# Preparing two attentions under the input projection, and joining two preparation stages

## The chip, the cores and the metric

The kernel runs on one core of a Trainium2 chip. The metric is device time in microseconds (us) of one execution. The five engines of the core each run their own instruction stream: TensorE (PE, with its weight loads as PEld), VectorE (DVE), ScalarE (ACT), GpSimd (POOL) and SyncE (SP), which here only issues DMAs. Semaphores order them. Granted clock is the share of TensorE's full clock of 2.4 GHz that it was given; 0.50 is 1.2 GHz.

## What is computed

Two transformer blocks over 512 tokens of width 1024 in float32. The first block has two layers, each a feed-forward network, a mixer, and a second feed-forward network. The change lies in the mixer, which the two layers run once each:

```python
h = rms_norm(x, mix_norm[l])
(sb_q, sb_k, sb_v, mla_cq, mla_ckv, mla_kr, nsa_q, ck, cv, sk, sv, wk, wv,
 nsa_gate, merge_gate) = split(h @ w_in[l])
# latent attention (MLA), 8 heads
q  = (rms_norm(c_q, q_norm) @ w_uq).reshape(B, S, 8, 96)
kv = (rms_norm(c_kv, kv_norm) @ w_ukv).reshape(B, S, 8, 128)   # 64 key columns, 64 value columns
k  = concat(kv[..., :64], broadcast(k_r))                      # 64 + 32 columns
q, k = rms_norm(q, gain_q), rms_norm(k, gain_k)                # then rope on the last 32 columns
# sparse attention (NSA), 8 heads, 2 groups, width 64
q = rope(rms_norm(nsa_q, q_gain)); k_s, k_w = rope(rms_norm(sk | wk, k_gain))
k_cmp = rope(rms_norm(compress(ck), k_gain)); v_cmp = compress(cv)   # gelu MLP over 31 windows of 32 tokens
p_cmp = softmax(q k_cmp)   # 31 compressed keys; used beside the selected and the window attention
```

The second block (gated delta rule, mLSTM, a product-key expert layer that gathers rows from memory) is not touched.

## The kernel before

Each stage is a function with one `nc.Block()`: all engines meet at its end before the next stage starts. A layer of the first block runs, in this order: `ffn`, `in_projection`, `mla_prepare`, `attention("mla")`, `nsa_prepare`, `compressed_attention`, `attention("nsa")`, `attention("stick")`, `merge`, `ffn`. Tokens are cut into `TB = 4` blocks of 128.

**`in_projection` (L528).** Eight steps write the queries and keys of the stick-breaking attention; then `TOK_STEPS = 6` steps write all other projections, token by token, into `m.tok`. Each of the six steps covers `TOK_C = 372` columns of the weights. The weights of a step are loaded by SP (L567) when TensorE is done with the step two before, cast by ScalarE (`split_tok`, L639), and their rest formed by VectorE (L678); only then may TensorE begin. Results leave PSUM through ScalarE (two token blocks, L644) and VectorE (the other two, L683). The six steps are written as loops over `tok_rounds` with two slots. The columns lie in the order given, so the latent vectors `cq` and `ckv`, the queries `nq` and the keys `sk`, `wk` are spread over steps 1 to 5. GpSimd has nothing to do here.

**`mla_prepare` (L721).** SP loads the gains and the two up-projection weights. ScalarE sums squares of the latents, VectorE scales them (L853, L854), TensorE turns them (L801), ScalarE copies them out with the gain (L771). Then, per token block `t`: `up(t)` on TensorE (L813 for the queries, L816 for keys and values), four copies by ScalarE (L787, L788), and a chain of VectorE instructions, each waiting for the one before (`link`): key copy, squares (L866, L868), sums (L867, L869), scale of the queries (L875), gain (L876), rotation (L838, L839, L842). GpSimd does the same scale, gain (L887, L888) and rotation for the keys at the same time. TensorE turns the 16 head tiles (L831) and ScalarE copies them (L778).

**`nsa_prepare` (L1144).** SP loads the small constants and `cmp_w1` (2 MB, L1186). ScalarE squares, VectorE sums (L1272). GpSimd copies `ck` and `cv` doubled (L1325), TensorE turns them (L1226), VectorE adds positions into `windows` (L1287), TensorE multiplies by `w1` (L1233, 32 products) and `w2` (L1239). Queries are scaled and rotated by VectorE and keys by GpSimd, block by block, then turned (L1247, L1252) and copied by ScalarE. Last comes the chain for the compressed keys (L1305 to L1316), whose two turns are L1257.

**`compressed_attention` (L1352).** 32 score products (L1375), a softmax on VectorE and ScalarE (L1413 to L1429), 32 turns (L1385), eight copies by ScalarE (L1397).

Two helpers: `chained(...)` makes each instruction wait for the one before on its engine; `tok(m, name)` is the columns of one projection in `m.tok`.

Of the kernel before, what the change touches and what calls it, by code (L numbers as in the profile page):

```python
# [15 lines left out]
P = 128  # L16
# [269 lines left out]
def ffn(core, m, name, entry, leaving, wi_dram, wo_dram):  # L286
# [40 lines left out]
    with nc.Block() as block:  # L327
# [124 lines left out]
        def _(dve):  # L452
# [40 lines left out]
            def update(c):  # L493
# [14 lines left out]
TOK_SIZES = dict(sb_v=HW, cq=Q_LORA, ckv=KV_LORA, kr=ROPE, nq=HW, ck=KV_W, cv=KV_W, sk=KV_W, sv=KV_W, wk=KV_W,  # L508
                 wv=KV_W, gate=BRANCHES * HEADS)
# [18 lines left out]
def in_projection(core, m, entry, qk_dram, tok_dram):  # L528
# [20 lines left out]
    tok_rounds = TOK_STEPS // SLOTS  # L549
    assert QK_STEPS == 2 * QK_SLOTS  # L550
    HERE = range(2)

    def qk_use(n):

        return n // QK_SLOTS + (0 if n % QK_SLOTS in HERE else 1)

    with nc.Block() as block:
        @block.sync
        def _(sp):
# [6 lines left out]
            def load_tok(r, i):  # L566
                sp.dma_start(tok_raw[i], one(tok_in, r * SLOTS + i)).then_inc(tok_loaded[i], 16)  # L567
# [3 lines left out]
            load_tok(0, 0)  # L571
            for n in range(QK_SLOTS, QK_STEPS):
                sp.wait_ge(qk_done[n % QK_SLOTS], n // QK_SLOTS)
                load_qk(n)
                if n == QK_SLOTS:
                    load_tok(0, 1)
            with sp.Fori(1, tok_rounds) as r:
                for i in range(SLOTS):
                    sp.wait_ge(tok_done[i], r)
                    load_tok(r, i)  # L580
            core.zero_past(sp)

        @block.tensor
        def _(pe):
# [19 lines left out]

            def by_token(r, i, first):
                pe.wait_ge(tok_ready[i], r + 1)
                if first and i == 0:
                    for j in range(QK_SLOTS):
                        pe.wait_ge(qk_copied[j], QK_STEPS // QK_SLOTS)
                if not first:  # L610
                    pe.wait_ge(tok_copied_act[i], r)
                    pe.wait_ge(tok_copied_dve[i], r)
# [8 lines left out]
            for i in range(SLOTS):  # L621
                by_token(0, i, True)
            with pe.Fori(1, tok_rounds) as r:
                for i in range(SLOTS):
                    by_token(r, i, False)

        def tok_out(r, i, t):
            return m.tok[:, t, bass.ds((r * SLOTS + i) * TOK_C, TOK_C)]

        @block.scalar  # L630
        def _(act):
# [5 lines left out]
            def split_tok(r, i):  # L637
                act.wait_ge(tok_loaded[i], r * 16 + 16)
                nc.scalar.copy(tok_hi[i], tok_raw[i]).then_inc(tok_hi_ready[i], 1)  # L639

            def tok_copy(r, i):
                act.wait_ge(tok_done[i], r + 1)
                for t in (0, 1):
                    last = nc.scalar.activation(tok_out(r, i, t), m.bank[:, i * TB + t, 0:TOK_C], ACT.Copy, scale=m.rate_tok[:, t:t + 1])  # L644
                last.then_inc(tok_copied_act[i], 1)

# [4 lines left out]
            split_tok(0, 0)  # L651
            for n in range(QK_SLOTS, QK_STEPS):
                split_qk(n)
                if n == QK_SLOTS:
                    split_tok(0, 1)
            act.wait_ge(by_tok["rate_ready"], 1)
            with act.Fori(0, tok_rounds - 1) as r:
                for i in range(SLOTS):
                    tok_copy(r, i)
                    split_tok(r + 1, i)  # L660
            for i in range(SLOTS):
                tok_copy(tok_rounds - 1, i)

        @block.vector
        def _(dve):
            def split_qk(n):
# [9 lines left out]
            def split_tok(r, i):  # L676
                dve.wait_ge(tok_hi_ready[i], r + 1)
                nc.vector.tensor_tensor(tok_lo[i], tok_raw[i], tok_hi[i], ALU.subtract).then_inc(tok_ready[i], 1)  # L678

            def tok_copy(r, i):  # L680
                dve.wait_ge(tok_done[i], r + 1)
                for t in (2, 3):
                    last = nc.vector.tensor_scalar(tok_out(r, i, t), m.bank[:, i * TB + t, 0:TOK_C], m.rate_tok[:, t:t + 1], None, ALU.mult)  # L683
                last.then_inc(tok_copied_dve[i], 1)

# [5 lines left out]
            split_tok(0, 0)  # L691
            for n in range(1, QK_STEPS):
# [3 lines left out]
                if n == 1:  # L696
                    split_tok(0, 1)
            with dve.Fori(0, tok_rounds - 1) as r:
                for i in range(SLOTS):
                    tok_copy(r, i)  # L700
                    split_tok(r + 1, i)
            for i in range(SLOTS):
                tok_copy(tok_rounds - 1, i)
# [17 lines left out]
def mla_prepare(core, m, uq_dram, ukv_dram, norm_dram, gain_dram):  # L721
# [4 lines left out]
    w_uq = m.w[:, 8192:8192 + 2 * NQ].rearrange("p (k c) -> p k c", k=2)  # L726
    w_ukv = m.w[:, 8192 + 2 * NQ:8192 + 2 * NQ + NKV]
    latent = m.z[:, 4096:4096 + 1536].rearrange("p (t c) -> p t c", t=TB)
    latent_t = m.late[:, 0:1536].rearrange("p (k t) -> p k t", k=3)
    places = (m.z[:, 4096:4096 + 2 * NQ], m.late[:, 1536:1536 + 2 * NQ])  # L730
    q_tok, k_tok = ([place[:, i * NQ:(i + 1) * NQ] for place in places] for i in range(2))
    key_scales = [m.small[:, 240 + 8 * i:248 + 8 * i] for i in range(2)]
    turn = m.z[:, 7168 - 1024:7168 - 1024 + 4 * HEADS * ROPE].rearrange("p (n h c) -> p n h c", n=4, h=HEADS)
    squares = m.square.rearrange("p a b -> p (a b)")
    sums = m.small[:, 0:8]
    head_sums = m.small[:, 8:24]
    gains = m.small[:, 24:27]
    head_gain = m.small[:, 32:32 + 2 * QK_MLA]
    loaded, weights_loaded = core.sem("mla_gains_loaded"), core.sem("mla_weights_loaded")
    squared, root_in, rooted = core.sem("mla_squared"), core.sem("mla_root_in"), core.sem("mla_rooted")  # L740
    latent_ready, turned, latent_copied = (core.sem(f"mla_latent_{n}") for n in ("ready", "turned", "copied"))
# [2923 lines left out]
```

## Time and profile before

| | us |
|---|---|
| three runs, median (lowest to highest) | 5145.88 (5144.67 to 5152.36) |
| the profiled execution, its own time | 5150.86 |
| span of its profile | 5149.0 |
| mean granted clock of TensorE | 0.928 |

The span counts from the first to the last instruction; 1.9 us of the profiled execution's time lie around it. In the rows, times of day are us from the start of the span; a group "x12" stands for twelve instructions.

### The profile page before, as it was taken

What the parts mean: (1) busy time and instruction counts of PE and PEld (TensorE: products, weight loads), DVE (VectorE), ACT (ScalarE), POOL (GpSimd) and SP (SyncE); (2) the same over time, 40 slices, a digit from 0 to 9 for tenths busy, and PEclk for the clock granted to TensorE, in tenths of its full rate; (3) what the DMA queues carried; (4) which work ended last, traced back from release to release, by engine and by line L of the source; (5) the groups of instructions that cost most, each with busy time, mean ns of one, the idle gap of its engine ahead of it and who ended that gap; (6) DMA issues with size and microseconds to landing.
All of it is one profiled execution on the core that took longest, in us unless ns stands there. A gap on an engine that the chain in (4) does not pass through costs nothing. (4 is left out here: it accounts for less than half of the span.)

```text
span 5149.0 us, 55615 instructions
## 1 busy us (share of the span) xinstructions
PE 4347.9 (84%) x19168; PEld 3115.7 (61%) x19168; DVE 2780.1 (54%) x4809; ACT 1393.6 (27%) x2479; POOL 1203.6 (23%) x1281
## 2 busy tenths in 40 slices
PE   7999768999999998778999999697921777777788
PEld 6888555878878878546878877487720222222233
DVE  4433558544434442667444333766589666667632
ACT  3222336332222222345232222332300111111121
POOL 0000213000000000213000000000156777777766
PEclk9999769999999999779999999788965999999999
DMA  3222000322222221001222221000279999999998
GB/s 120 98 82 96 12 18 19 105 90 90 102 86 98 100 87 59 18 1 68 88 91 97 102 79 65 1 1 29 83 288 329 408 407 408 402 407 409 409 374 349
DMA packets 199899, 794.83 MB, mean 154 GB/s; under 512 B 23729, under 2 KB 24241, under 8 KB 186545
## 3 DMA queue, kind: packets, MB, share of 16 engines
q0 software_dynamic: 147456, 536.94, 26.5%
q1 hardware_dynamic: 52272, 255.77, 14.0%
q8 instruction: 90, 1.47, 0.1%
q14 instruction: 81, 0.66, 0.0%
HBM read 790.52 MB, written 2.10 MB: 154 GB/s over the span
## 5 line engine op out<-in xcount | busy, mean ns | idle before, releaser
L109 PE MATMUL bank<-arena_rounded,weights_rounded 128*128 128x512 f32 (+1 forms) x3072 | 1202.6, 391 | 17.1 <-DVE weights_rounded L1633 6.5
L111 PE MATMUL bank<-arena_rounded,weights_rounded 128*128 128x512 f32 (+1 forms) x3072 | 1198.6, 390 | 0.0
L3306 PE MATMUL bank<-arena 128*128 128x512 f32 x1920 | 925.3, 613 | 232.1 <-DMA arena<-peer_v,arena 229.8
L3306 PEld LDWEIGHTS bank<-arena 128*128 128x128 f32 x1920 | 332.9, 189 | 821.8 <-DMA arena<-peer_v,arena 557.0
L110 PE MATMUL bank<-h_t_rounded,weights_rounded 128*128 128x512 f32 x1872 | 729.9, 390 | 0.0
L109 PEld LDWEIGHTS bank<-arena_rounded,weights_rounded 128*128 128x128 f32 x3072 | 577.7, 188 | 143.5 <-issue 9.4
L111 PEld LDWEIGHTS bank<-arena_rounded,weights_rounded 128*128 128x128 f32 x3072 | 577.5, 188 | 124.5
L3258 POOL DMA_INDIRECT weights<-peer_u,arena x512 | 483.8, 945 | 198.3 <-issue 119.8
L3258 POOL DMA_INDIRECT arena<-peer_v,arena x512 | 484.6, 946 | 178.8 <-issue 139.0
L110 PE MATMUL bank<-arena_rounded,weights_rounded 128*128 128x512 f32 (+1 forms) x1200 | 469.3, 391 | 0.0
L3338 ACT ACTIVATE arena<-const_sb,arena 128x128 f32<-128x128 f32 x480 | 189.8, 401 | 894.5 <-PE bank L3306 893.3
L887 POOL TENSOR_TENSOR arena<-arena,small 128x768 f32<-128x768 f32 x8 | 18.0, 2245 | 1768.7 <-DVE small L873 1768.7
L3455 DVE CUSTOM_DVE_ANT_0 weights<-weights,bank 128x1024 f32<-128x1024 f32 x256 | 312.2, 1220 | 167.4 <-DMA weights<-peer_u,arena 163.4
L110 PEld LDWEIGHTS bank<-h_t_rounded,weights_rounded 128*128 128x128 f32 x1872 | 352.0, 188 | 74.1
L3455 DVE CUSTOM_DVE_ANT_0 arena<-weights,bank 128x1024 f32<-128x1024 f32 x256 | 312.1, 1219 | 151.5 <-DMA weights<-peer_u,arena 150.0
L461 DVE TENSOR_TENSOR scratch<-bank,tail 128x512 f32<-128x512 f32 x88 | 60.8, 691 | 398.8 <-PE bank L111 398.8
L474 DVE TENSOR_TENSOR weights_rounded<-weights,weights_rounded 128x1024 fp32r<-128x1024 f32 x88 | 107.1, 1224 | 292.8 <-ACT weights_rounded L424 292.8
L110 PEld LDWEIGHTS bank<-arena_rounded,weights_rounded 128*128 128x128 f32 x1200 | 225.8, 188 | 47.2
L412 ACT CAST weights_rounded<-weights 128x2048 fp32r<-128x2048 f32 x80 | 152.9, 1911 | 297.9 <-PE bank L111 297.9
L2382 POOL TENSOR_TENSOR weights<-scratch 128x2048 f32<-128x2048 f32 x1 | 3.6, 3599 | 939.2 <-POOLq L2137 939.2
L455 DVE TENSOR_TENSOR weights_rounded<-weights,weights_rounded 128x2048 fp32r<-128x2048 f32 x80 | 183.3, 2292 | 31.4 <-ACT weights_rounded L412 31.4
L3294 PE MATMUL bank<-const_sb,h_t 128*128 128x128 f32 x32 | 6.1, 364 | 201.6 <-DVEq L3513 197.9
(490 smaller groups left out, 6152.7 us busy)
## 6 DMA issues: line engine op xcount, KB each, us to landing
weights<-ffn_wi SPq DMA_DIRECT2D x80, 1024.0 KB, 4.8
weights<-ffn_wo SPq DMA_DIRECT2D x88, 512.0 KB, 3.3
weights<-merge_w SPq DMA_DIRECT2D x48, 768.0 KB, 4.1
weights<-w_in_tok SPq DMA_DIRECT2D x12, 1488.0 KB, 6.3
weights<-w_in_fm SPq DMA_DIRECT2D x30, 512.0 KB, 3.2
arena<-ffn_wi SPq DMA_DIRECT2D x8, 1024.0 KB, 8.1
arena<-w_in_qk SPq DMA_DIRECT2D x16, 512.0 KB, 3.5
weights<-w_out SPq DMA_DIRECT2D x16, 512.0 KB, 4.5
```

What stands on the lines that cost most here:

```text
L109: nc.tensor.matmul(out, left[0], right[0], start=start, stop=False)
L110: nc.tensor.matmul(out, left[0], right[1], start=False, stop=False)
L111: return nc.tensor.matmul(out, left[1], right[0], start=False, stop=stop)
L412: nc.scalar.copy(flat(up_hi[i]), up_raw[i]).then_inc(up_hi_ready[i], 1)
L455: nc.vector.tensor_tensor(flat(up_lo[i]), up_raw[i], flat(up_hi[i]), ALU.subtract).then_inc(up_ready[i], 1)
L461: nc.vector.tensor_tensor(scaled_b, m.bank[:, 2 * i + 1, :], m.rate_row, ALU.mult).then_inc(b_scaled[i], 1)
L474: nc.vector.tensor_tensor(down_lo[i], down_raw[i], down_hi[i], ALU.subtract).then_inc(down_ready[i], 1)
L887: link(nc.gpsimd.tensor_tensor(k, k, per_head(key_scales[t % 2], QK_MLA), ALU.mult))
L3258: nc.gpsimd.indirect_dma_start(to[n], None, table, bass.IndirectOffsetOnAxis(ap=index[:, i * N + n:i * N + n + 1], axis=0))\
L3306: last = nc.tensor.matmul(m.bank[:, PE_BANK[t % 2] + b, :], diagonal[:, n, :], row_v[n][:, b * SEQ:(b + 1) * SEQ], start=False, stop=stop)
L3338: nc.scalar.activation(diagonal[:, n, :], m.ident, ACT.Copy, scale=weight).then_inc(diagonal_ready[n], 1)
L3455: v.tensor_tensor_reduce(out=junks[n % 2], in0=row_u[n], in1=wide(H_BANK[t % 2]), scale=1.0, scalar=0.0, op0=ALU.mult, op1=ALU.add, accum_ ...
```

## The change

- `in_projection`: the columns of the weights are put in another order on the host (`cq, ckv, kr, nq, sk, wk, ck, cv, sb_v, ...`). The loops are written out step by step. Behind the copies of steps 1 to 4 ScalarE and VectorE also get the squares, scales and rotation of the NSA queries, and the scaling of the latents, all in the old place of the data. GpSimd forms four tables (gain times cosine or sine), rotates `kr` once for all heads, and scales and rotates `sk` and `wk`. SP also loads the gains, the NSA constants and the two up-projection weights here.
- `mla_prepare`: no DMA, no squares of latents, and nothing on GpSimd. Squares are made by ScalarE; VectorE scales the keys behind the query, from the rotated `kr`. The head gains are applied by ScalarE when it copies the turned heads, and by the tables. The values get a place of their own (`mla_v`), so that three copies replace four.
- `nsa_prepare` and `compressed_attention` are one stage. Its weights `cmp_w1` are loaded under the MLA attention (`fetched=`). Queries and keys are only turned and copied; the doubled copies are made by TensorE, with products of half width that write the upper or the lower 64 partitions. VectorE takes the key copies and half of the last copies.

```diff
-TOK_SIZES = dict(sb_v=HW, cq=Q_LORA, ckv=KV_LORA, kr=ROPE, nq=HW, ck=KV_W, cv=KV_W, sk=KV_W, sv=KV_W, wk=KV_W, ...
+TOK_SIZES = dict(cq=Q_LORA, ckv=KV_LORA, kr=ROPE, nq=HW, sk=KV_W, wk=KV_W, ck=KV_W, cv=KV_W, sb_v=HW, sv=KV_W, wv=KV_W, ...
 # in_projection, SP
+            sp.dma_start(m.nsa_small[:], small_dram...).then_inc(gains_loaded, 16)      # and two more small ones
+            for i in range(QK_SLOTS):
+                sp.wait_ge(qk_done[i], QK_STEPS // QK_SLOTS)
+            sp.dma_start(m.w_uq, ...).then_inc(up_loaded, 16)
+            sp.dma_start(m.w_ukv, ...).then_inc(up_loaded, 16)
 # in_projection, ScalarE
+            for step in range(TOK_STEPS):
+                tok_copy(step)
+                if step + SLOTS < TOK_STEPS:
+                    split_tok(step + SLOTS)
+                if step == 1:
+                    latent_squares()      # 12 squares with sums, wait, root
+                elif step == 2:
+                    query_squares()       # 4 squares of nq, one of sk, each waiting for VectorE's sums; root
+                elif step == 3:
+                    window_squares()
 # in_projection, VectorE
+                if step == 1:
+                    latents()             # mean, reciprocal, 8 scalings
+                elif step == 2:
+                    query_scales()        # 5 sums, mean, wait for the root, reciprocal
+                    dve.wait_ge(tables_ready, 1)
+                    queries(0)            # 4 tensor_tensor of 128x512 each, chained
+                    queries(1)
+                elif step == 3:
+                    window_scales()
+                    queries(2)
+                elif step == 4:
+                    queries(3)
 # in_projection, GpSimd: 6 table products, 4 for kr, then for sk and wk behind scales_ready:
+                link(nc.gpsimd.tensor_tensor(x, x, scale, ALU.mult))
+                for g in range(GROUPS):
+                    link(nc.gpsimd.tensor_tensor(turn_k[:, 0], k, nsa_table[:, 1, 0], ALU.mult))
...
 # mla_prepare, ScalarE per block
+                nc.scalar.copy(q..., m.bank[:, 0:2, 0:384]...)
+                nc.scalar.copy(k[:, :, 0:HD], kv_of(0))
+                nc.scalar.copy(m.mla_v[:, t, :]..., kv_of(1)).then_inc(up_copied, 1)
+                act.wait_ge(up_copied, t + 1)
+                nc.scalar.activation(squares[t % 2][:, 0:NQ], q_tok[t % 2], ACT.Square)
+                nc.scalar.activation(by_head(squares[t % 2][:, NQ:]), k[:, :, 0:HD], ACT.Square).then_inc(squared, 1)
+                act.wait_ge(root_in, t + 1)
+                nc.scalar.activation(head_sums, head_sums, ACT.Sqrt).then_inc(rooted, 1)
+                if t >= 1:
+                    copy_heads(t - 1)
 # mla_prepare, VectorE per block: 2 sums, 2 small, root, 2 small, 1 of 128x768, 3 of 128x256, then the keys:
+                nc.vector.tensor_tensor(k[:, :, 0:HD], k[:, :, 0:HD], per_head(head_sums[:, 8:16], HD), ALU.mult)
+                nc.vector.tensor_tensor(k[:, :, HD:QK_MLA], spread(m.k_rope[:, t, :], HEADS), per_head(...), ALU.mult).then_inc(k_ready, 1)
 # nsa_prepare, TensorE: the order
+            for i, name in enumerate(("ck", "cv")):          # 32 products of 64 columns
+                for g in range(GROUPS):
+                    for t in range(TB):
+                        for odd in range(2):
+                            last = nc.tensor.matmul(m.bank[pair_half(odd), 4 + 2 * i + g, ...], tok(m, name)[...], m.ident[:, odd::2], ...)
+            last.then_inc(cmp_turned, 1)
+            for t in range(3):
+                turn_queries(t)
+            for kv in range(2):
+                pe.wait_ge(windows_ready, 4 * kv + 4)
...                                                          # 16 products with w1 each
+            turn_queries(3)
+            for t in range(3):
+                turn_keys(t)                                 # 2 turns and 4 products of half width
+            pe.wait_ge(hidden_ready, 1)                      # w2 for keys, w2 for values, turn_keys(3), kc turns, scores, turns
...
```

## Rows read from the trace of the kernel before

**Rows 1.** The page's busy time, share of the span, instructions.
```profile
PE 4347.9 (84%) x19168; PEld 3115.7 (61%) x19168; DVE 2780.1 (54%) x4809; ACT 1393.6 (27%) x2479; POOL 1203.6 (23%) x1281
```

**Rows 2.** Waits of SP, both layers: us in total, times, longest.
```profile
SPq L749 <- PEq L749: 138.4, 2, 69.3
SPq L1182 <- PEq L1182: 106.3, 2, 53.2
SPq L1365 <- PEq L1365: 44.8, 2, 22.4
```

**Rows 3.** Windows of the stages, first layer: us; PE, PEld, DVE, ACT, POOL; clock.
```profile
444.40:542.20 97.80, 97.69 (x576) 97.41 (x576) 18.68 (x15) 15.93 (x15) 0.00 (x0) 1.00 0.17 63
543.50:617.00 73.50, 37.53 (x124) 25.02 (x125) 50.71 (x71) 22.45 (x56) 28.01 (x20) 0.72 0.06 20
672.20:750.80 78.60, 39.86 (x218) 36.21 (x219) 39.66 (x58) 22.11 (x40) 25.60 (x32) 0.54 0.08 29
```

**Rows 4.** Timeline of in_projection, ScalarE and VectorE, steps 4 and 5.
```profile
515.98 2.68 ACT L639 CAST weights_rounded<-weights 128x2976 fp32r<-128x2976 f32 x1 [5.18 <-DMA weights<-w_in_tok]
518.69 3.26 DVE L678 TENSOR_TENSOR weights_rounded<-weights,weights_rounded 128x2976 fp32r<-128x2976 f32 x1 [7.77 <-ACT weights_rounded L639]
525.91 1.12 DVE L683 TENSOR_SCALAR arena<-bank,tail 128x372 f32<-128x372 f32 x2 [3.96 <-PE bank L111]
```

**Rows 5.** Timeline of mla_prepare, TensorE.
```profile
549.34 2.82 PE L801 MATMUL bank<-const_sb,arena 128*128 128x128 f32 x12 [7.23 <-DVE arena L854]
553.03 5.03 PE L813 MATMUL bank<-weights,arena 128*128 128x384 f32 x8 [0.87 <-ACT arena L771]
561.70 2.85 PE L813 MATMUL bank<-weights,arena 128*128 128x384 f32 x8 [1.93 <-ACT arena L788]
564.39 1.88 PE L816 MATMUL bank<-weights,arena 128*128 128x512 f32 x4
574.23 3.65 PE L831 MATMUL bank<-const_sb,arena 128*96 128x128 f32 x16 [7.96 <-DVE arena L842]
```

**Rows 6.** Timeline of mla_prepare, VectorE.
```profile
567.40 0.96 DVE L875 TENSOR_TENSOR arena<-arena,small 128x768 f32<-128x768 f32 x1
568.39 2.11 DVE L876 TENSOR_TENSOR arena<-arena,small 128x768 f32<-128x768 f32 x1
```

**Rows 7.** Timeline of mla_prepare, GpSimd.
```profile
569.76 2.39 POOL L888 TENSOR_TENSOR arena<-arena,small 128x768 f32<-128x768 f32 x1
```

**Rows 8.** Timeline of ScalarE: one PSUM copy, one square.
```profile
559.81 0.48 ACT L787 COPY arena<-bank 128x384 f32<-128x384 f32 x1 [6.92 <-PE bank L816]
...
674.27 0.63 ACT L1194 ACTIVATE scratch<-arena 128x512 f32<-128x512 f32 x1 [1.02 <-DVE small L1272]
```

**Rows 9.** Timeline of TensorE: end of the MLA attention, NSA preparation, compressed attention.
```profile
669.28 2.04 PE L972 MATMUL bank<-scratch,arena 128*64 128x128 f32 x32
...
685.78 13.88 PE L1233 MATMUL bank<-arena,weights 128*128 128x62 f32 x64 [8.70 <-DVE arena L1287]
...
726.04 0.42 PE L1257 MATMUL bank<-const_sb,arena 31*128 31x31 f32 x2 [4.15 <-DVE arena L1316]
727.00 7.04 PE L1375 MATMUL bank<-cmp_kv,weights 64*128 64x31 f32 x64 [0.54 <-PEq L1182]
743.78 6.03 PE L1385 MATMUL bank<-const_sb,arena 128*31 128x128 f32 x32 [9.74 <-DVE arena L1429]
```

**Rows 10.** Timeline of VectorE in the NSA preparation.
```profile
680.52 5.12 DVE L1287 TENSOR_TENSOR arena<-bank,nsa_small_sb 64x496 f32<-64x496 f32 x8
...
719.90 0.28 DVE L1305 COPY arena<-bank 31x128 f32<-31x128 f32 x1
```

**Rows 11.** Windows of the granted clock; columns as in rows 3.
```profile
570.00:572.00 2.00, 0.00 (x0) 0.00 (x0) 1.97 (x2) 0.00 (x0) 2.00 (x1) 0.78 0.00 0
620.00:638.00 18.00, 17.93 (x76) 12.12 (x74) 8.89 (x31) 6.69 (x31) 0.00 (x0) 0.50 0.00 0
685.80:699.70 13.90, 13.87 (x64) 13.68 (x64) 4.95 (x7) 0.00 (x0) 9.19 (x12) 0.50 0.00 0
```

More of the change, by code:

```diff
@@ L619, in by_token, with tok_out @@
                 last.then_inc(tok_done[i], 1)
[L621 to L628, printed above, removed]
+        def tok_out(step, t):
+            return m.tok[:, t, step * TOK_C:(step + 1) * TOK_C]
         @block.scalar
@@ L696, in _ @@
                 if n == 1:
[L697 to L703, printed above, removed]
+                    split_tok(1)
+            for step in range(TOK_STEPS):
+                tok_copy(step)
+                if step + SLOTS < TOK_STEPS:
+                    split_tok(step + SLOTS)
+                if step == 1:
[10 more added lines that the diff above has]
+                    queries(3)
@@ L729, in mla_prepare @@
     latent_t = m.late[:, 0:1536].rearrange("p (k t) -> p k t", k=3)
[L730 to L735, printed above, removed]
+    q_tok, k_tok = ([m.w[:, 8192 + (2 * i + j) * NQ:8192 + (2 * i + j + 1) * NQ] for i in range(2)] for j in range(2))
@@ L736, in mla_prepare @@
+    by_head = lambda x: x.rearrange("p (h c) -> p h c", h=HEADS)
+    squares = [m.z[:, 2048 + i * 1280:2048 + (i + 1) * 1280] for i in range(2)]
+    turn = m.z[:, 4608:4608 + 2 * HEADS * ROPE].rearrange("p (n h c) -> p n h c", n=2, h=HEADS)
     head_sums = m.small[:, 8:24]
     gains = m.small[:, 24:27]
-    head_gain = m.small[:, 32:32 + 2 * QK_MLA]
-    loaded, weights_loaded = core.sem("mla_gains_loaded"), core.sem("mla_weights_loaded")
-    squared, root_in, rooted = core.sem("mla_squared"), core.sem("mla_root_in"), core.sem("mla_rooted")
@@ new lines, in _ @@
+            pe.wait_ge(k_copied, 1)
+            pe.wait_ge(kc_copied, 1)
+            for b in range(TB):
+                for h in range(HEADS):
+                    at_ = (b * HH + h // 2) * N_CMP
+                    last = nc.tensor.matmul(m.bank[:, SCORE + h % 2, at_:at_ + N_CMP], m.nsa_q[pair_half(h), h // 2, b * P:(b + 1) * P],
+                                            m.k_cmp[pair_half(h), h // HH, :], start=True, stop=True)
+            last.then_inc(score_done, 1)
+            pe.wait_ge(scaled, 1)
@@ new lines, in _ @@
+            pe.wait_ge(k_copied, TB)
+            pe.wait_ge(vc_copied, 1)
+            for b in range(TB):
+                for e in range(2):
+                    i = 2 * b + e
+                    if i >= len(P_BANKS):
+                        before = i - len(P_BANKS)
+                        pe.wait_ge(p_copied_dve if before % 2 else p_copied_act, before // 2 + 1)
+                    for j in range(HH):
+                        at_ = (b * HH + j) * N_CMP
+                        last = nc.tensor.transpose(m.bank[0:N_CMP, P_BANKS[i % len(P_BANKS)], j * P:(j + 1) * P],
+                                                   scores[:, e, at_:at_ + N_CMP], m.ident[:])
+                    last.then_inc(turned, 1)
@@ L1845, in rows, with column @@
         return np.broadcast_to(v[:, None, :], (L, P, v.shape[-1]))
+    def column(n):
+        out = np.ones((L, P, 1), np.float32)
+        out[:, :HD, 0] = f(n)[:, :HD]
+        return out
     w_in = f("w_in")
     n_tok = 2 * HW + TOK_W
+    ends = 2 * HW + np.cumsum([TOK_SIZES[n] for n in TOK_GIVEN])
+    given = {n: w_in[:, :, e - TOK_SIZES[n]:e] for n, e in zip(TOK_GIVEN, ends)}
     gates = w_in[:, :, n_tok:].reshape(L, DK, P, BRANCHES, DK, P).transpose(0, 4, 3, 2, 1, 5).reshape(L, DK, BRANCHES, P, -1)
```

655 lines of the change are left out of this document (319 added, 336 removed).

## Prediction

> **What bounds the kernel now.** I read the page first, then SP's waits, then windows cut at the stages, then the timelines of the stages touched. By the page TensorE is busy 84% of the span [rows 1]; this is an average, and the windows split it. In the six token steps of `in_projection` TensorE works 97.69 of 97.80 us at full clock, while VectorE and ScalarE work 18.68 and 15.93 us and GpSimd nothing [rows 3]. `mla_prepare` takes 73.5 us, of which VectorE works 50.71 and TensorE 37.53; the NSA preparation with the compressed attention takes 78.6 us with no engine over 40 us [rows 3]. SP, which has nothing to do there, waits for the end of these stages 69.3, 53.2 and 22.4 us at the longest, and the totals over two layers are twice that [rows 2], so the second layer is like the first. The reader is to see in this: two stages, 152.1 us per layer, 304 us in all, are chains of small dependent steps, with a barrier behind them; the stage ahead of them has idle VectorE, ScalarE and GpSimd under a full TensorE.
>
> **In_projection: what is added.** TensorE gets nothing, so the stage grows only if TensorE waits. The tight place is step 5. Its weights are cast by ScalarE at 515.98 to 518.66, and VectorE may form their rest from then on (3.26 us) [rows 4]. Step 4 ends at 525.91 [rows 4], so VectorE must begin by 522.6. In the new order it has, ahead of that, five sums and the scales, two calls of `queries`, and the copies of step 3. The squares can't start before the cast of step 4, one step (16.3 us) ahead of 518.66, at 502.4. VectorE's own rest of step 4 goes to 505.7; then five sums (0.65 each, two thirds of 0.96 for 768 columns [rows 6]), mean, root and reciprocals: about 5 us, to 510.6. Eight products of 512 columns cost 0.7 each undisturbed, and at most 1.15 where GpSimd holds them up: 6 to 9 us, so to 517 or 520. The copies (1.12 [rows 4]) end by 521. There are 1.6 us left in the worse case. `latents` (some 3 us of VectorE behind 4 us of squares on ScalarE) and the parts behind steps 3 and 4 have a whole step of 16.3 us each. SP's two large loads are queued after the last load of the eight steps and ahead of the load for step 2, which waits for step 0 of TensorE for another 17 us, so they delay nothing. I take 0.5 us per layer for the stage, with bounds of 0 and 5 (both of VectorE's products ahead of the cast and its rest doubled).
>
> Here contention speaks against the change. In `mla_prepare` VectorE's first 768-column product takes 0.96 us and its second 2.11 [rows 6]; GpSimd's own products run back to back beside it, the next from 569.76 for 2.39 us [rows 7]. The new stage puts GpSimd beside VectorE, but takes GpSimd away from `mla_prepare`. The Trainium skill (SBUF — State Buffer, Who interferes with whom) says that VectorE with two SBUF inputs and GpSimd reading SBUF share a port pair as a lock, so that the later one blocks until the other ends. By that rule some 15 us of GpSimd work for the keys could all fall on VectorE's queue, and step 5 would wait for it; the trace agrees with the kind of delay, a product held 1.15 us.
>
> **Mla_prepare.** Away go the loads, the squares, VectorE's scaling: TensorE's first turn is at 549.34 [rows 5] and can now be at 543.6. The lead to the end of `up(0)`: twelve turns (2.82 us at half clock [rows 5], half of that at full clock), a first copy, then 2.85 and 1.88 for the products [rows 5]: 7.5 us. In each block ScalarE, in order, does three copies (0.48 for 384 columns [rows 8]; 2048 columns, overlapped, 1.8), two squares (0.63 for 512 [rows 8]; 1.4 for 1280), waits for VectorE's two sums and two small ones (2.1), root 0.3, and four head copies with a scale (0.6 each, 2.4): 8.0 us. VectorE does those 2.1 and then 4.2: two small 0.4, one of 768 (0.96), three of 256 (0.42 each), the keys 0.7 and 0.4, and gaps. TensorE does 4.6 for `up` and 1.8 (full clock) to 3.65 (half [rows 5]) for the turns. So ScalarE is the longest, just ahead of TensorE. The path: lead 7.5; block 0: copies, then `up(1)` behind them, 6.4; block 1: 8.9 (`up(2)` is queued behind the turns of block 0, which wait for the keys' scale); block 2: 8.1; block 3 to its root 5.6; the tail: query 2.8, keys 1.2, last turns and copy 2, barrier and start 1.5: 7.5. Sum 44.0. I take 45.0 for clock dips; before 73.5; gain 28.5 us.
>
> **The joined NSA stage.** Its sum, with TensorE's rows at half clock (the window 685.8:699.7 shows 0.50 throughout, busy as TensorE is [rows 11]): 32 half-width products for `ck`, `cv`, not in the trace; between 0.064 us per instruction (two column halves side by side, 128 columns, full clock [rows 9]) and 0.133, 64 instructions give 4.1 to 8.5, taken 5.3, near the like-shaped row; half of the windows 2.6 (5.12 for all eight [rows 10]) while the query turns run; products with `w1` 13.9 [rows 9]; one query turn and three key turns 5.0; `w2` 0.6; the compressed-key chain with its root 4.4 and turn and copy 0.8, against 6.5 before from 719.90 to 726.46 [rows 9, 10]; scores 7.04 [rows 9]; softmax 9.74 [rows 9]; turns 6.03 [rows 9]; last copy and barrier 1.1. Sum 56.5 against 78.6: 22.1. The stage starts at full clock, since the attention ends so; if some of this holds, products shrink. I take 23.5 us. What is saved is the squares and scales (8 us to the windows), the four rounds of scale, rotate, turn after the products (18 us), and the weights are fetched under 55 us of attention.
>
> **Sum.** Per layer 28.5 + 23.5 - 0.5 = 51.5, twice 103. The profiled execution's 5150.9 becomes 5047.9; it stood 5.0 above the median, so I forecast 5145.9 - 103 = 5043 for the median. The rest of the kernel is unchanged.
>
> **Rivals.**
> 1. *The clock stays low* in `mla_prepare`. For it: it fell to 0.5 about 5 us after TensorE ran dry (0.78 as the mean of 570:572 [rows 11]), and was 0.50 for 18 us in which TensorE was busy 17.93 [rows 11]. Against: the new gaps are about 2 us, and the products of `up` at 561.70 ran at full speed, 2.85 instead of 5.03 [rows 5]. Price: `up` 8.4 instead of 4.6 on the path three to four times, gain 14.5 instead of 28.5; with NSA at its slow end (20 us) 34 per layer, 68 in all: 5078. The Trainium skill (TensorE: Matmul & The Clock Gate, Part 4) says that turns do not count as busy for the clock, which would make this case of turns between short products; here its time would be this same 5078, and I give it less weight because the products are two thirds of TensorE's new work. Chance 0.17.
> 2. *The clock stays full* in the NSA stage, as nothing lets TensorE run dry before the softmax: products with `w1` 7 us less, scores 3.5, turns and others 3: gain 34 to 37 there, with `mla_prepare` at 30: 65 per layer, 5016. Against: at 685.8 the clock was low and 14 us of small products did not lift it [rows 11]. Chance 0.16.
> 3. *Step 5 waits* for VectorE, held by GpSimd: 5 us per layer, and the clock may fall behind the stall, 5 more: 41 per layer, 5063. Chance 0.08.
> 4. *Slower.* The same stall, but in every step: to lose 51.5 us per layer, all that VectorE gets in the stage (3 + 5 + 18 + 2 = 28 us), all of GpSimd's keys (15) and a half clock behind each stall (9) would have to stand in TensorE's way, 52 us. From there on the kernel is slower; at most it would be some 5150 to 5160. The idle VectorE (79 of 98 us [rows 3]) speaks against it. Chance 0.02.
> 5. *It moves nothing*: the stages are shorter but what follows takes it back. The attention behind them starts with all its data in place, at a barrier. Chance 0.01.
>
> **Numbers.** Likeliest: the sum, 0.56, with 5028 to 5060 as its own range. The range over the cases: 5014 to 5078. A run of this kernel can tell 0.2% (10 us) from no change. Faster 0.96, same 0.02, slower 0.02.
>
> **What would show it.** The step from 444.4 to 543.5 is as long as before, TensorE without a gap at step 5, GpSimd busy there. `mla_prepare` between 42 and 49 us, ScalarE its fullest engine, no GpSimd, VectorE's 768-column product 0.96. The joined stage 50 to 57 us, with `w1` products 13.9 or nearer 7. Wrong would be: a gap in TensorE before step 5 or 4; head copies or PSUM copies with strides that take far longer than 0.6; `mla_prepare` above 55; or an attention that starts slower.

## Result and the profile after

The changed kernel runs in 5008.76 us (median of 8 runs, 5004.07 to 5010.36) against 5150.08 (median of 8, 5141.42 to 5152.36). The ratio is 0.9728, with a 95% interval of 0.9718 to 0.9739: 141 us less. I had forecast 103 us less (5043, range 5014 to 5078). The side was right; the time is below the range.

The profiled execution of the changed kernel took 5015.93 us, 7 above the median and above all eight runs, and that turns out to matter. The page's first part, to be read against [rows 1]:

```profile
PE 4312.0 (86%) x19312; PEld 3082.1 (61%) x19312; DVE 2735.0 (55%) x4801; ACT 1393.8 (28%) x2475; POOL 1140.1 (23%) x1225
```

GpSimd and VectorE have less to do in all (63.5 and 45.1 us), TensorE 36 us less though it has 144 more instructions: much of its work ran at a higher clock. SP's waits for the ends of the two stages (engine and line it waits for; us in total, times, longest), which stand for those of [rows 2]:

```profile
SPq L1290 <- PEq L1290: 96.4, 2, 52.5
SPq L898 <- PEq L898: 77.8, 2, 39.1
```

`mla_prepare` went from 69.3 to 39.1 us at the longest. The joined stage has 52.5 and therefore 43.9 in the other layer: the same instructions, 8.6 us apart. Before, both layers were alike. Windows of in_projection's six steps, `mla_prepare`, and the joined stage of layers 1 and 2, with the columns of [rows 3] (the first window runs on to the barrier and is 2.1 us longer than that of [rows 3] for this reason):

```profile
443.60:543.50 99.90, 97.76 (x577) 97.42 (x576) 44.44 (x55) 24.77 (x49) 20.83 (x24) 1.00 0.21 75
543.70:585.90 42.20, 29.61 (x124) 18.57 (x124) 22.19 (x48) 24.77 (x43) 0.00 (x0) 0.88 0.00 1
639.60:692.80 53.20, 39.14 (x290) 32.71 (x290) 21.32 (x39) 11.85 (x18) 0.00 (x0) 0.58 0.00 1
2067.80:2112.30 44.50, 29.67 (x290) 25.31 (x290) 21.32 (x39) 11.83 (x18) 0.00 (x0) 0.77 0.00 1
```

The granted clock of the last two is 0.58 and 0.77, where before it was 0.54 [rows 3]. Cut at the barriers, in us:

| stage | before, layers 1 and 2 | after | gained |
|---|---|---|---|
| in_projection, whole | 149.8, 150.9 | 149.9, 148.3 | 2.5 |
| mla_prepare | 73.4, 74.7 | 42.3, 42.2 | 63.6 |
| MLA attention (its code changes only by one load) | 55.2, 55.1 | 53.6, 52.0 | 4.7 |
| NSA preparation with compressed attention | 78.6, 78.7 | 53.3, 44.6 | 59.4 |
| everything else, code unchanged | | | 5 |

The sum is 135 between the two profiled executions.

**The cover in in_projection held.** VectorE around step 4 to 5, which answers to [rows 4] (start, us of one, engine, line):

```profile
509.97 0.69 DVE L784 TENSOR_TENSOR arena<-arena,scratch 128x512 f32<-128x512 f32 x1
510.70 1.42 DVE L785 TENSOR_TENSOR arena<-arena 128x512 f32<-128x512 f32 x1
512.16 1.11 DVE L786 TENSOR_TENSOR arena<-arena 128x512 f32<-128x512 f32 x1
...
520.09 3.25 DVE L740 TENSOR_TENSOR weights_rounded<-weights,weights_rounded 128x2976 fp32r<-128x2976 f32 x1
```

and GpSimd beside it:

```profile
510.08 1.49 POOL L854 TENSOR_TENSOR arena<-arena,scratch 128x512 f32<-128x512 f32 x1 [29.40 <-DVE scratch L772]
511.65 1.06 POOL L857 TENSOR_TENSOR arena<-arena 128x256 f32<-128x256 f32 x1
```

A product of two operands of 512 columns takes 0.69 us where it begins ahead of GpSimd's, and 1.42 and then 1.11 to 1.12 beside GpSimd. The rest of step 5's weights (L740) is done at 523.3, and TensorE starts that step at 526.0 without a gap: 2.7 us were left. The Trainium skill (SBUF — State Buffer, Who interferes with whom) says that a VectorE instruction with two SBUF inputs and GpSimd reading SBUF share a port pair as an exclusive lock; these rows agree.

**mla_prepare.** TensorE, the last round of `up` and the last two turns of heads (L938), against [rows 5]:

```profile
567.15 2.75 PE L918 MATMUL bank<-arena 128*128 128x384 f32 x8
569.73 1.88 PE L923 MATMUL bank<-arena 128*128 128x512 f32 x4
573.61 2.71 PE L938 MATMUL bank<-const_sb,weights 128*96 128x128 f32 x16 [2.00 <-DVE weights L990]
581.36 3.65 PE L938 MATMUL bank<-const_sb,weights 128*96 128x128 f32 x16 [5.04 <-DVE weights L990]
```

The products stay at full-clock lengths (2.75 and 1.88) to the end. The clock is 0.50 only from 31.1 us after the start of the stage on (34.9 in layer 2), as the windows show (columns as above, the clock stands behind the five engines):

```profile
543.70:574.80 31.10, 24.45 (x102) 14.46 (x103) 16.64 (x36) 18.29 (x33) 0.00 (x0) 1.00 0.00 1
574.80:585.00 10.20, 5.16 (x24) 4.12 (x22) 5.55 (x12) 5.80 (x10) 0.00 (x0) 0.50 0.00 0
```

Then the last turns take 3.65 us instead of 2.02, and in the attention behind them the clock is low again from 2.5 us (2.9) on. The stage is not always so smooth: in the traces of three experiments that leave it alone (the longer wait, the same wait filled, the late weights) one of the two layers has 0.50 for 3.4 us from 15.1 us on, and takes 43.7 us.

**The joined stage, layer 1:**

```profile
639.67 2.10 PE L1315 MATMUL bank<-const_sb,arena 128*64 128x64 f32 x64 [0.93 <-PEq L1029]
641.71 1.53 PE L1299 MATMUL bank<-const_sb,arena 128*128 128x128 f32 x12
644.41 12.09 PE L1324 MATMUL bank<-arena,weights 128*128 128x62 f32 x64 [1.18 <-DVE arena L1420]
...
668.97 7.04 PE L1350 MATMUL bank<-cmp_kv,weights 64*128 64x31 f32 x64 [0.39 <-ACT cmp_kv L1387]
685.75 6.14 PE L1364 MATMUL bank<-const_sb,arena 128*31 128x128 f32 x32 [9.74 <-DVE arena L1461]
```

and layer 2:

```profile
2067.83 2.11 PE L1315 MATMUL bank<-const_sb,arena 128*64 128x64 f32 x64 [0.93 <-PEq L1029]
...
2072.58 7.36 PE L1324 MATMUL bank<-arena,weights 128*128 128x62 f32 x64 [1.18 <-DVE arena L1420]
2079.77 0.61 PE L1299 MATMUL bank<-const_sb,arena 128*128 128x128 f32 x4
...
2088.39 0.30 PE L1341 MATMUL bank<-const_sb,arena 31*128 31x31 f32 x2 [2.57 <-DVE arena L1438]
2089.09 5.98 PE L1350 MATMUL bank<-cmp_kv,weights 64*128 64x31 f32 x64 [0.39 <-ACT cmp_kv L1387]
2104.81 6.57 PE L1364 MATMUL bank<-const_sb,arena 128*31 128x128 f32 x32 [9.75 <-DVE arena L1461]
```

Both begin alike: the doubled copies of `ck` and `cv` in 2.1 us, the query turns, then 1.18 us in which TensorE waits for VectorE's windows. After that the 64 instructions with `w1` (L1324) take 12.09 us in one layer and 7.36 in the other. The clock falls 6.9 us after the start of the stage in layer 1, and stays at 0.50 for 44.4 us; in layer 2 it holds up to 22.6 us, a microsecond into the scores, which come behind a wait of 2.57 us (L1341). Windows on both sides of the fall, layer 1 and then layer 2:

```profile
639.70:646.50 6.80, 5.62 (x95) 5.32 (x95) 4.59 (x8) 4.35 (x6) 0.00 (x0) 1.00 0.01 2
646.50:690.80 44.30, 32.41 (x190) 26.55 (x190) 15.37 (x30) 6.83 (x11) 0.00 (x0) 0.50 0.00 0
2067.80:2090.30 22.50, 18.33 (x216) 15.42 (x217) 10.36 (x23) 8.51 (x13) 0.00 (x0) 1.00 0.01 2
2090.30:2110.80 20.50, 10.75 (x75) 9.58 (x74) 10.23 (x15) 2.75 (x4) 0.00 (x0) 0.50 0.00 0
```

The same wait of 1.18 us stands ahead of the `w1` products in both layers, so this wait alone does not say which way it goes.

### The profile page after: what moved, and what is told of

Its sections match the earlier page's. It is cut to its first block and busy times, and to the rows that moved or that the text cites. A ratio compares the mean times of both kernels' runs of the same rounds, so it can differ in the third digit from the quotient of the medians.

```text
span 5014.1 us, 55707 instructions
## 1 busy us (share of the span) xinstructions
PE 4312.0 (86%) x19312; PEld 3082.1 (61%) x19312; DVE 2735.0 (55%) x4801; ACT 1393.8 (28%) x2475; POOL 1140.1 (23%) x1225
## 5 line engine op out<-in xcount | busy, mean ns | idle before, releaser
L109 PE MATMUL bank<-arena_rounded,weights_rounded 128*128 128x512 f32 (+1 forms) x3072 | 1202.6, 391 | 17.1 <-DVE weights_rounded L1677 6.5
L110 PEld LDWEIGHTS bank<-arena_rounded,weights_rounded 128*128 128x128 f32 x1200 | 226.0, 188 | 47.3
L1199 POOL TENSOR_TENSOR arena<-weights 128x128 f32<-128x128 f32 (+3 forms) x64 | 78.7, 1264 | 509.9 <-DVE weights L1164 509.9
```

The lines of the kernel that those rows point to most:

```text
L109: nc.tensor.matmul(out, left[0], right[0], start=start, stop=False)
L110: nc.tensor.matmul(out, left[0], right[1], start=False, stop=False)
L1199: nc.gpsimd.tensor_tensor(probs[:, slot, e, 0:keys], m.odds[:, slot, e, 0:keys], m.left[:, slot, e, 1:keys + 1], ALU.mult).then_inc(ready, 1)
```

## Experiments

**MLA half alone.** The attention side of the NSA as before (squares, scales and its two stages), the MLA side changed.

```diff
 # in_projection: only latent_squares() / latents(), and GpSimd's kr; no query_squares, window_squares, queries
-nsa_prepare(core, m)                      # joined
+nsa_prepare(core, m, ...); compressed_attention(core, m)   # the two stages of before
-fetched=(m.w[:, 8192:12288], a["cmp_w1"][l])
```

> The changed kernel with the NSA preparation and the compressed attention as before, in two stages, and none of the NSA work under the input projection; the latents, the tables, the early loads, the new column order and the new MLA preparation stay. The stage tables of the two profiles give the MLA half 63.6 us in the preparation and 4.7 us in the attention behind it, so 68 us under the kernel before, about 5082. My sum ahead of the change gave this half 57 us (5093). If the two halves help each other (a warm clock handed on), the half alone gives clearly less than 63 us.

Measured: 5080.54 us (5070.75 to 5082.07, 4 runs), ratio 0.9864 (0.9849 to 0.9879), 66 us gained beside before's 5146.97. `mla_prepare` was 42.2 us in both layers. So the MLA half is worth 66 us, the attention behind it included, where my sum had 56. The changed kernel is another 72 us below this one; they belong to the NSA half, for which my sum had 47. (66 and 72 are 3 us short of 141; by the ratios the halves are 70 and 71.) Most of the miss is in the NSA half.

**The wait before `w1` made longer.** TensorE waits for all eight windows instead of the first four.

```diff
-                pe.wait_ge(windows_ready, 4 * kv + 4)
+                pe.wait_ge(windows_ready, 8)
```

> The changed kernel, but TensorE waits for all eight windows before the first product with w1, 2.6 us later than for four. Theory of the clock: the longer idle time drops the clock to 0.5 before the 64 instructions in both layers, they take 13.9 us, and the stage is 54 to 56 us in both, where the profile of the changed kernel had 53.3 and 44.6; total 10 to 20 us over the changed kernel, 5019 to 5029. Rival, that only the queue counts: 2.6 us per layer, 5014.

Measured: 5040.44 us (5031.17 to 5042.6), ratio 0.9787 (0.9774 to 0.9801): 32 us slower than the changed kernel for 2.58 us more of waiting per layer, and 11 more than I expected at most. The joined stage took 57.1 and 55.8 us. Against 44.6 in both layers that is 24 of the 32 us; the other 8 lie outside the stage that was edited, and no run tells why. TensorE, and the window of these products with its clock:

```profile
646.85 13.91 PE L1324 MATMUL bank<-arena,weights 128*128 128x62 f32 x64 [3.76 <-DVE arena L1420]
```
```profile
646.85:660.75 13.90, 13.90 (x65) 13.90 (x66) 0.00 (x0) 0.00 (x0) 0.00 (x0) 0.50 0.00 0
```

**The same wait, filled.** Four products of 512 columns, whose result nothing reads, go ahead of that long wait. They write the bank of the hidden layer before `w1` does.

```diff
+            for _ in range(4):
+                nc.tensor.matmul(m.bank[:, HIDDEN, :], m.ident[:], m.x[:, 0, :], start=True, stop=True)
             for kv in range(2):
-                pe.wait_ge(windows_ready, 4 * kv + 4)
+                pe.wait_ge(windows_ready, 8)
```

> The changed kernel in which TensorE waits for all eight windows, as in e4_wait_both, but works off four products of 128x512 float32 into a bank that is overwritten afterwards while it waits. Theory of the clock: what e4_wait_both lost (31 us) is the clock that the longer idle time drops; with the gap filled the stage is 44 to 47 us in both layers and the total 5009 to 5015. Rival, the late start itself costs: as e4_wait_both, about 5040, or more.

Measured: 5015.4 us (5004.89 to 5019.41), ratio 0.9741 (0.9728 to 0.9755). 25 of the 32 us come back, though the data are as late as in the run before and TensorE has more to do (its rows, and the window of the `w1` products with its clock):

```profile
642.85 3.60 PE L1321 MATMUL bank<-x_t,const_sb 128*128 128x512 f32 x8
646.77 7.36 PE L1326 MATMUL bank<-arena,weights 128*128 128x62 f32 x64 [0.32 <-DVE arena L1422]
```
```profile
646.80:654.10 7.30, 7.30 (x66) 7.30 (x67) 0.00 (x0) 0.00 (x0) 0.00 (x0) 1.00 0.00 0
```

The products with `w1` start at the same distance from the start of the stage (7.3 us) and take 7.36 instead of 13.91. The stage is 45.5 us in layer 1 and 48.2 in layer 2, where the scores and last turns ran at 0.50; I had expected 44 to 47 in both. The two kernels differ in the four products alone, so most of the price of the wait is the clock of what follows and not its length: 25 of 32 us. The Trainium skill (TensorE: Matmul & The Clock Gate, HAM oscillation) says, of a kernel whose TensorE waits for data between short bursts, that it is throttled again at every wait and pays for the change of the clock each time; these runs agree, with 0.50 granted behind the 3.76 us wait and 1.00 behind the filled one.

**The changed kernel's own wait, filled.** One such product before `w1`.

> The changed kernel with one more product of 128x512 float32 into a bank that is overwritten afterwards, in TensorE's idle 1.2 us ahead of the products with w1. Theory of the clock: full clock is kept into the products in both layers, these take about 7 us instead of 12.1, and both stages are 44 to 46 us; total 0 to 9 us under the changed kernel, 5000 to 5009. Rival, the clock does not hang on this gap: the stage is again 53 us in one layer or both, and the total 5009 or up to 2 us more.

Measured: 5007.77 us (5001.2 to 5011.95), ratio 0.9726 (0.9713 to 0.974): no difference from the changed kernel that can be told. In its profile both layers' stages are short (42.9 and 44.6). The eight runs of the changed kernel lie 6 to 12 us below its profiled one, about the price of one layer at the low clock (8.7); so the profile shows in layer 1 what happens now and then, and the common run is like layer 2 in both. That last is inferred from the times, not seen in a trace of those runs. Other traces fit. Three experiments below keep this stage and its wait of 1.18 us as changed. With GpSimd's keys both layers took 44.6 us. With less slack and with ScalarE's new order layer 1 took 53.3 and layer 2 at most 44.6, and these two profiled executions (5025.27 and 5022.54 us) lie 13 and 9 us above the medians of their kernels. So the unfilled wait went well in five of eight stages and the filled one in two of two: that the one product did anything is not shown.

**Late weights.** `cmp_w1` is loaded at the start of the joined stage, not under the MLA attention.

```diff
-fetched=(m.w[:, 8192:12288], a["cmp_w1"][l])
+            sp.dma_start(m.w[:, 8192:12288], w1_dram).then_inc(w1_loaded, 16)      # nsa_prepare, SP
+            pe.wait_ge(w1_loaded, 16)                                             # TensorE, before w1
```

> The changed kernel with cmp_w1 (2 MB) loaded at the start of the NSA preparation instead of under the MLA attention. In the kernel before the load took 8.6 us to land, and the products with w1 can start 4.8 us into the stage: TensorE starts 3.8 us later. By the queue alone 4 us per layer, 5017. By the theory of the clock the idle time drops it before the 64 instructions, which costs 8 to 10 us more per layer: 5033 to 5037, near e4_wait_both.

Measured: 5043.05 us (5030.8 to 5044.74), ratio 0.9792 (0.9778 to 0.9805), 34 us slower; the stage is 58.7 and 58.1 us:

```profile
647.01 13.88 PE L1327 MATMUL bank<-arena,weights 128*128 128x62 f32 x64 [5.03 <-DMA weights<-cmp_w]
```

The wait is 3.85 us longer than in the changed kernel (3.21 in layer 2), the stage 14.1 and 13.5 longer than its common 44.6: in layer 1 3.85 of it are the wait itself, 6.5 the products with `w1` at half clock, the rest turns and scores behind them. The two stages hold 28 of the 34 us. Of the NSA half's 72 us the early load thus carries 34, for a wait that is 3.2 to 3.9 us longer per layer.

**Keys back on GpSimd** in `mla_prepare`: the two products that scale the keys, everything else as changed.

```diff
-                nc.vector.tensor_tensor(k[:, :, 0:HD], k[:, :, 0:HD], per_head(head_sums[:, 8:16], HD), ALU.mult)
-                nc.vector.tensor_tensor(k[:, :, HD:QK_MLA], ...).then_inc(k_ready, 1)
+                nc.vector.tensor_copy(key_scales[t % 2], head_sums[:, 8:16]).then_inc(key_scale, 1)
+                nc.gpsimd.tensor_tensor(k[:, :, 0:HD], ..., per_head(key_scales[t % 2], HD), ALU.mult)
+                nc.gpsimd.tensor_tensor(k[:, :, HD:QK_MLA], ...).then_inc(k_ready, 1)
```

> The changed kernel with the two key products of each block in the MLA preparation back on GpSimd, beside VectorE's query work. Lock theory (a product of one engine holds the other's up): VectorE's 0.96 and 0.42 us products take 1.1 to 2 us, the queries are ready 1 to 2 us later, the keys no earlier, and the stage is 2 to 4 us longer per layer: 5012 to 5017. Rival, work in parallel: VectorE is 1.1 us per block shorter and the stage 1 to 3 us shorter: 5003 to 5007.

Measured: 5020.66 us (5016.83 to 5028.69), ratio 0.9754 (0.974 to 0.9767), 12 us slower; `mla_prepare` takes 47.4 and 44.6 us, against 42.3 and 42.2; in the first of the two the clock was also 0.50 for 6.9 us from 15.3 us on. VectorE's 768-column product, and GpSimd's at the same moment:

```profile
1981.24 1.83 DVE L987 TENSOR_TENSOR weights<-weights,small 128x768 f32<-128x768 f32 x1
```
```profile
1981.21 1.04 POOL L1000 TENSOR_TENSOR weights<-weights,small 128x512 f32<-128x512 f32 x1 [23.27 <-DVE small L985]
1982.21 1.33 POOL L1001 TENSOR_TENSOR weights<-weights,small 128x256 f32<-128x256 f32 x1
```

1.83 us instead of 0.96, and the next 0.72 instead of 0.42: the queries are 1.2 us later per block, while GpSimd saves VectorE 1.1. Nothing is won on VectorE, and TensorE's first turns wait 3.2 to 3.3 us instead of 2.0. GpSimd is better idle there.

**Less slack in in_projection.** `queries(2)` one step earlier, so that step 5's rest comes later on VectorE.

```diff
                     queries(0)
                     queries(1)
+                    queries(2)
                 elif step == 3:
                     window_scales()
-                    queries(2)
```

> The changed kernel with the third query call of the input projection moved ahead of VectorE's copies of step 3, so that its rest of step 5 is done 4.5 us later. It was done at 523.3 us, 2.7 us before TensorE began step 5. Theory of the slack: TensorE waits 1.8 to 2.3 us per layer, 5013 to 5014. Rival, the slack is larger or the wait is given back: 5009.

Measured: 5012.53 us (5006.5 to 5025.27), ratio 0.9737 (0.9724 to 0.975), which the times alone don't tell from the changed kernel. The profile shows it: the rest is formed from 523.32 on (rows below, VectorE and TensorE; it was 520.09), and TensorE waits 1.00 us for it (0.73 in layer 2). I had expected 1.8 to 2.3: against the start of the stage the rest came 3.5 us later and not 4.5, as the four products of `queries(2)` took 0.69 us each, since GpSimd was idle by then. Less the slack of 2.7 us that leaves 0.8, about what was seen. The projections took 151.1 and 149.3 us, which says nothing: with the changed kernel's code they lie between 148.3 and 151.2 in the other traces.

```profile
523.32 3.25 DVE L740 TENSOR_TENSOR weights_rounded<-weights,weights_rounded 128x2976 fp32r<-128x2976 f32 x1
```

```profile
526.62 0.44 PE L109 MATMUL bank<-weights_rounded,arena_rounded 128*128 128x372 f32 x1 [1.00 <-DVE weights_rounded L740]
```

**Four waits filled.** From the changed kernel: four products ahead of the last head turns in `mla_prepare`, one before `w1`, two before the compressed keys' turns, eight under the softmax.

```diff
+                if t == TB - 1:                                        # mla_prepare
+                    pe.wait_ge(up_copied, TB)
+                    for _ in range(4): nc.tensor.matmul(m.bank[:, 0, :], m.ident[:], m.x[:, 0, :], ...)
...
+            for _ in range(8): nc.tensor.matmul(m.bank[:, KC, :], m.ident[:], m.x[:, 0, :], ...)   # under the softmax
             pe.wait_ge(scaled, 1)
```

> The changed kernel with such filling products in four idle places of TensorE: four ahead of the last head turns of the MLA preparation, one ahead of the products with w1, two ahead of the compressed-key turns, eight under the softmax of the compressed attention. Theory of the clock: scores 3.5 us and turns 2.5 us shorter, head turns 1.6, and the attentions behind both stages begin at full clock, 2 to 4 us each: 8 to 10 us per layer, 4989 to 4993. Rival, the attentions drop the clock by their own small products and the fillings delay as much as they save: 5000 to 5009.

Measured: 4995.27 us (4991.21 to 4997.64), ratio 0.9707 (0.9693 to 0.972), 13.5 us faster than the changed kernel (11 by the ratios, each taken beside its own runs of the kernel before), a little less than the 16 to 20 that I expected. Stages: MLA attention 47.3 us in both layers (53.6 and 52.0), joined stage 40.0 (53.3 and 44.6). The attention behind the joined stage, which I had expected 2 to 4 us shorter, gained nothing: 93.8 us (93.9 and 94.5), with the clock at 0.50 from 5 us after its start on. The fillings and what follows them:

```profile
575.13 4.41 PE L934 MATMUL bank<-x_t,const_sb 128*128 128x512 f32 x8
580.20 2.02 PE L942 MATMUL bank<-const_sb,weights 128*96 128x128 f32 x16 [0.66 <-DVE weights L994]
...
652.16 4.25 PE L1359 MATMUL bank<-cmp_kv,weights 64*128 64x31 f32 x64 [0.39 <-ACT cmp_kv L1398]
656.35 9.97 PE L1363 MATMUL bank<-x_t,const_sb 128*128 128x512 f32 x16
666.16 3.68 PE L1375 MATMUL bank<-const_sb,arena 128*31 128x128 f32 x32
```

Head turns 2.02 instead of 3.65; scores 4.25 instead of 5.98 to 7.04; the last turns 3.68 instead of 6.14 to 6.57. The eight fillings last 9.97 us, just the softmax's 9.75.

**ScalarE's order in mla_prepare.** The head copies of block t-1 go ahead of the wait for block t's root, without and with the fillings.

```diff
+                if t >= 1:
+                    copy_heads(t - 1)
                 act.wait_ge(root_in, t + 1)
                 nc.scalar.activation(head_sums, head_sums, ACT.Sqrt).then_inc(rooted, 1)
-                if t >= 1:
-                    copy_heads(t - 1)
```

> The changed kernel without filling products, with the same order on ScalarE. Theory: mla_prepare from 42.2 to 37 to 39.5 us, the kernel at 4998 to 5003 us. Rival: the stage at 41 to 43 us, the kernel at 5006 to 5010 us.

> The kernel with the filling products in both stages, and in mla_prepare ScalarE copies the turned heads of block t-1 ahead of the wait for block t's root instead of behind it. Theory (ScalarE is the longest engine of that stage: 8.3 and 7.7 us from block to block in the profile of the changed kernel, 2.1 to 2.2 of them waiting for VectorE's sums): the four head copies (2.39 us) go into that wait, the cadence falls to VectorE's and TensorE's own 6.4 to 6.8 us, the stage from 41 to 42.5 to 37 to 39.5 us, the whole kernel to 4986 to 4990 us. Rival (the turns of block t-1 wait for VectorE's keys and come too late, so the copies now delay the root, and VectorE or TensorE is as long as ScalarE was): the stage stays at 41 to 43 us, the kernel at 4994 to 4998 us.

Measured: 5013.92 us without fillings (5004.68 to 5029.81, ratio 0.9746, 0.9728 to 0.9764) and 4992.07 with them (4986.92 to 4995.33, ratio 0.9701, 0.9688 to 0.9714); neither can be told from its like without the new order. The filled stage is 0.8 to 0.9 us shorter (40.1 and 41.7 for 41.0 and 42.6), not 3 to 5: the theory falls. Without fillings it took 42.8 (with a dip of the clock at 15.2 us) and 41.0 us, and the attention behind it began at 0.50 and took 54.4 and 53.2, so that what the stage gave was taken back. ScalarE's wait at block 2 only moved, from VectorE's sums to TensorE's products:

```profile
562.10 0.22 ACT L973 ACTIVATE small<-small 128x16 f32<-128x16 f32 x1
565.05 0.80 ACT L964 COPY weights<-bank 128x768 f32<-128x768 f32 x1 [2.73 <-PE bank L923]
```

and TensorE's `up(2)` at 560.55 is late because it is queued behind turns that wait for VectorE:

```profile
558.70 2.02 PE L942 MATMUL bank<-const_sb,weights 128*96 128x128 f32 x16 [1.99 <-DVE weights L994]
560.55 2.75 PE L918 MATMUL bank<-arena 128*128 128x384 f32 x8
```

I read the stage as bound by the ring through three engines (copies, squares, sums, scale, turns, next `up`) and by no single one of them. The two runs show that ScalarE's order is not the bound; the ring is my reading of these rows. The filled one has the lowest median of all kernels here, though it can't be told from the one with fillings alone.

## Why the prediction was right in sign and wrong in size

**In_projection, 0.5 per layer.** Right within what can be told: the stage is 0.1 us longer in layer 1 and 2.6 shorter in layer 2, and the same code came to 148.3 to 151.2 us in the other traces, by the clock at its start. The slack at step 5 was 2.7 us where I had at least 1.6, and the experiment with less slack fits that. Products beside GpSimd cost 1.11 to 1.42, one of them above my "at most 1.15". That bound was a misreading: 1.15 us is what the held product in [rows 6] took over its 0.96, not what a product takes beside GpSimd. The eight took 9.0 us in all, the upper end of my 6 to 9. Rival 3 did not occur.

**mla_prepare, 28.5 gained per layer.** 31.8 measured. By my terms: lead 6.6 (had 7.5), cadence 6.4, 8.3, 7.8 (6.4, 8.9, 8.1), last block to its root 5.5 (5.6), tail 7.6 (7.5): 42.2 for 44.0, and the dips that I added 1 us for touch the tail alone in this trace (in three others one layer had one at 15.1 us, for 1.5 us of the stage). Rival 1 (the clock stays low) is refuted: the products kept full clock through the first 31 to 35 us, although turns and short waits lie between, and in the traces with the dip it was back at full after 3.4 us. The Trainium skill (TensorE: Matmul & The Clock Gate, Part 4) says that turns don't count as busy for the clock in the way products do; no run here separates turns from products, and among products they did not keep it down. One reading was wrong: ScalarE is not the fullest engine (24.77 us; TensorE has 29.61), and it is not the bound, as the change of its order shows.

**The attentions, 0.** Wrong by 4.7 us in the profile, 2.4 per layer. The attention behind `mla_prepare` has the low clock for 17.1 and 13.6 us instead of 20.5 and so is shorter, with the same instructions; with the wait ahead of the last head turns filled the clock is never low in it and it takes 47.3. I had looked only at whether its data were in place, not at the clock that it inherits.

**The joined NSA stage, 23.5 per layer: the step that failed.** It gained 25.3 and 34.1 in the profile, and, as inferred above, about 34 in both layers of the common run. What failed is the price of TensorE's terms: the sum was built from rows at half clock, because the trace of before showed 0.50 there, and in layer 2, as in five of eight traced stages, the clock was full up to the scores (`w1` 7.36 us for my 13.9). Those rows came from behind a wait of 8.70 us [rows 9]; the change left 1.18 us of it. The terms, had, layer 1 and layer 2: to the first `w1` product 7.9, 4.7, 4.7; `w1` 13.9, 11.9, 7.2; turns and `w2` 5.6, 10.1, 6.0; compressed keys 5.2, 2.6, 3.3; scores 7.04, 7.0, 6.0; softmax 9.74 in all; last turns 6.03, 6.1, 6.6. The `ck` and `cv` products took 2.1 us, below my lower bound of 4.1: they are 0.033 us per instruction, half of the row that I had taken as the least. The turns and `w2` were too small in my sum even at half clock (10.1 for 5.6), which the compressed keys beside them and the shorter lead made up for. So it is in part luck that layer 1 with its low clock came to 53.3, near the 55.1 that I had taken. The large part is the clock: 8.7 us between two layers with the same instructions, and 11 to 14 against the shorter of them with a wait of 3.8 or 5.0 us (2.6 to 3.9 of it the longer wait itself).

**Rival 2** (the clock stays full in the NSA stage; 65 per layer, 5016) had the mechanism and almost the size, with a chance of 0.16. My reason against it was that 14 us of small products had not lifted a low clock. That is so, and again in layer 1 here, but it is another question: whether such products bring down a full one. They did not in layer 2, up to 22.6 us after the start; but the scores and the last turns were at 0.50 there too (6.0 and 6.6 us), so the clock did not stay full until the softmax, as the rival had it, and its 65 us per layer is near the measured 70 partly through the other terms. It should have been asked what the change leaves of the gap ahead of them.

Beside the two stages the profiles differ by 12 us, where my sum had a loss of 1: the attention 4.7, the projection 2.5, unchanged stages 5. How much of the last two is chance of the clock from run to run can't be told from one profile each, and stays open.

## What to carry to other kernels

A duration of TensorE in a trace belongs to its clock, and the clock to what TensorE did ahead of it; when a change removes the wait, price what follows at both levels, in the next stage too. Where a wait in front of small products can't be removed, fill it with products that nobody reads: here some fifteen of them per layer made the kernel 11 to 13.5 us faster. Such a product pays only where the wait did cost the clock: ahead of the 1.18 us wait one made no difference that could be told. And before an engine is called the bound of a stage, ask what it waits for next once its own order is mended.

## What was not expected of the hardware

- A longer wait of TensorE (1.18 to 3.76 us, once per layer) cost 32 us in all, six times the added wait, 24 of them in the stage behind it; filling it gave back 25.
- 128x62 products keep a full clock (64 instructions in 7.36 us) but don't regain it: 12.09 to 13.91 us, and still 0.50 for some 34 us behind them, of which 9.7 are the softmax.
- Behind the same wait of 1.18 us the same program lost its clock in one layer and kept it in the other, so one profile of this kernel can be 8.7 us per layer off another. What decides it stays open.
